# Moving the first attention step of a hybrid trunk into the input projection

### Which function is being tuned?

```python
proj = h @ w_in                      # 1024 -> 3*512 + 3*512 + 8
c = cumsum(log_sigmoid(f_logit + b_f))
# stick-breaking head, per query block
z = qa @ ka.T * scale
log_not = where(strict, log_sigmoid(-z), 0)
rest = cumsum(log_not, reverse=True) - log_not
a_w = where(strict, exp(log_sigmoid(z) + rest), 0)
out_sb = a_w @ va
# forgetting head, per query block
s = qb @ kb.T * scale + c[q] - c[k]
out_fox = softmax(where(causal, s, -inf)) @ vb
return concat(out_sb, out_fox) @ w_out
```

### Which lines change?

The first step's scores are issued inside the last pair of the projection, between its products; its running sums and transposes come before the last pair's fourth product. ScalarE and VectorE do step 0 there too, in place of two splits of output-projection weights into high and low part, which move into steps 5 and 6. The table load of ScalarE comes inside the last pair. The scratch moves to rows 3 and 7 of the projection's operand and to four of V's rows of the first kind; the five transposes of V's second kind go into steps 1 and 2. The second head's Q and K are fetched ahead of V, and the memsets of `head_v` cover only the half that no copy writes.

```diff
-        log1p = spare[0:2]
-        softplus = spare[2:4]
-        weight = spare[4:6]
-        stick = spare[6]
+        log1p = [b0_rows[:, 0, 3, :], spare[0]]
+        softplus = [b0_rows[:, 1, 3, :], spare[1]]
+        weight = [b0_rows[:, 0, 7, :], spare[2]]
+        stick = spare[3]
...
-            sp.wait_ge(vt_even, QT)
-            sp.wait_ge(vt_odd, QT)
-            sp.wait_ge(v_zero, 2)
-            stage_v(0, 0)
-            stage_v(0, 1)
-            sp.wait_ge(unit_done, ph.n0 + QKV)
             sp.wait_ge(aug_ones, 6)
-            stage_qk(0, 1)
+            stage_qk(0, 1, ph.n0 + QKV)
+            for kind in range(2):
+                sp.wait_ge(vt_even, 2 * kind + 3)
+                sp.wait_ge(vt_odd, 3 * kind + 2)
+                for e in range(2):
+                    stage_v(0, e, (kind,))
...
             def pe_step(hp, g, first):
                 v, t = before(hp, g, 3, first), before(hp, g, 1, first)
+                if first and g == 0:
+                    return
                 if first and g == 1:
-                    for r in range(QT, 2 * QT):
-                        turn_v(r)
-
+                    pe.wait_ge(top_second_out, last_p.head + 1)
+                    t = None
                 stick_scores(hp, g)
...
                 if first and g == 1:
-                    pe.wait_ge(vt_even, QT)
-                    pe.wait_ge(vt_odd, QT)
+                    pe.wait_ge(drained, ph.n0 + QKV)
+                    pe.wait_ge(vt_even, 2)
                 fox_scores(hp, g)
+                if first and g == 1:
+                    for r in range(QT, QT + 3):
+                        turn_v(r)
+                elif first and g == 2:
+                    for r in range(QT + 3, 2 * QT):
+                        turn_v(r)
...
+            def first_scores():
+                pe.wait_ge(top_second_out, last_p.head)
+                pe.wait_ge(top_first_out, last_p.head)
+                stick_scores(0, 0)
+                fox_scores(0, 0)
+
+            for p in ph.pairs[:-1]:
+                pair(p, None)
+            pair(last_p, first_scores)
+            turn_v(0)
+            turn_v(1)
+            third(last_p)
+            pe.wait_ge(tri_ready, 1)
+            sticks(0, 0)
+            turn(0, 0)
+            turn_v(2)
+            fourth(last_p)
+            turn_v(3)
+            turn_v(4)
...
                     else:
-                        act.wait_ge(p2_done, p.s + 1)
-                        split(n1, 0)
+                        nc.scalar.preload_act_table_set("natural_log_exp_and_others")
                     u2_copy(ph, p, two)
...
                 else:
-                    act.wait_ge(p7_done, p.s + 1)
-                    split(n1 + 1, 1)
+                    act_log(0, 0)
+                    act.wait_ge(first_zero, 4)
+                    act_probs(0, 0)
                 u4_copy(ph, p, prev)
+                if nxt is None:
+                    act_split(0, 0)
...
+                if first and g > 4 and g < 7:
+                    split(ph.n0 + QKV + g - 5, g - 5)
...
+            dve_scores(0, 0)
+            c22_out(last_p)
+            dve_probs(0, 0)
+            v_turned_out(dve, 0, nc.vector.tensor_copy)
+            c12_out(last_p)
+            fox_turned(0, 0)
...
+                softplus_mask(0, 0)
+                pool.wait_ge(p5_done, ph.pairs[-1].s + 1)
+                nc.gpsimd.memset(v_tok[:, 1, QT - 1, :], 0.0).then_inc(v_pad, 1)
+                pool.wait_ge(v_pad, 2)
+                ones_and_pad(1)
...
-                            nc.gpsimd.memset(head_v[e][:, :, :, :], 0.0).then_inc(v_zero, 1)
+                            nc.gpsimd.memset(head_v[e][:, :, :, HD * (1 - e):HD * (2 - e)], 0.0).then_inc(v_zero, 1)
```

More of the change, by code:

```diff
@@ L175, in trunk @@
         h = sb("h", [P, DK, T])
-        b0_hi = sb("b0_hi", [P, DK, T], F32R)
-        b0_lo = sb("b0_lo", [P, DK, T], F32R)
+        operands = ExitStack()
+        b0_hi = sb("b0_hi", [P, DK, T], F32R, operands)
+        b0_lo = sb("b0_lo", [P, DK, T], F32R, operands)
+        operands.close()
+        b0_rows = sb("b0_rows", [P, 2, DK, T])
         raw_all = sb("raw_all", [P, RING * UNIT])
@@ L260, in trunk @@
             if e == 1:
-                stats = sb("stats", [P, 44], F32, late)[:, 0:12].rearrange("p (a b) -> p a b", a=3)
+                stats = sb("stats", [P, 44], F32, late)[:, 32:44].rearrange("p (a b) -> p a b", a=3)
         v_rows = sb("v_rows", [P, 8, T], F32, late)
@@ L281, in trunk @@
             turned_p.append(c_room[:, at:at + (i + 2) * P].rearrange("p (b q) -> p b q", q=P).bitcast(F32))
-        probs = [qk_room[:, 5 * P:7 * P], spare[7], sq, qk_room[:, 0:5 * P]]
+        probs = [qk_room[:, 5 * P:7 * P], b0_rows[:, 1, 7, :], sq, qk_room[:, 0:5 * P]]
         fg, fg_abs, fg_sum, fg_one = (fg_room[:, i, :] for i in range(4))
@@ L583, in steps, with first_of_all @@
             drain()
+        def first_of_all(hp, g):
+            return isinstance(hp, int) and hp == 0 and g == 0
         def before(hp, g, lag, first):
@@ L591, in v_bank @@
         def v_bank(r):
-            i, bank = {2: (2, 0), 7: (1, 1), 8: (2, 1), 9: (2, 0)}.get(r, (3, r % 2))
+            i, bank = {2: (2, 0), 7: (1, 1)}.get(r, (3, r % 2))
             return psum[i][:, bank, :]
@@ L626, in stage_heads, with stage_qk @@
         def stage_heads(sp, ph, fetch_out):
-            def stage_qk(hp, e):
+            def stage_qk(hp, e, free=None):
                 rows = slice(HD * e, HD * (e + 1))
@@ L643, in stage_qk @@
                 put(sb_kk[e][HD:P, 0:T], part(1, hp + 4))
-                put(fx_qq[e][0:HD, :], part(0, hp + 8))
-                put(fx_qq[e][HD:P, :], part(1, hp + 8))
                 put(fx_qc[e][0:HD, :], part(0, hp + 8))
-                put(fx_kk[e][0:HD, :], part(0, hp + 12))
-                put(fx_kk[e][HD:P, :], part(0, hp + 12))
                 put(fx_kc[e][0:HD, :], part(1, hp + 12))
@@ L651, in stage_qk, with stage_v @@
                 put(fx_kc[e][HD + 2:HD + 4, :], c_dram[2:4, bass.ds(head, 1), :].rearrange("k a t -> (k a) t"))
-            def stage_v(hp, e):
-                for kind in range(2):
+                if free is not None:
+                    sp.wait_ge(unit_done, free)
+                put(fx_qq[e][0:HD, :], part(0, hp + 8))
+                put(fx_qq[e][HD:P, :], part(1, hp + 8))
+                put(fx_kk[e][0:HD, :], part(0, hp + 12))
+                put(fx_kk[e][HD:P, :], part(0, hp + 12))
+            def stage_v(hp, e, kinds=(0, 1)):
+                for kind in kinds:
                     sp.dma_start(head_v[e][:, kind, :, HD * e:HD * (e + 1)],
@@ L707, in attn_pe @@
                     mm.then_inc(fg_mm, 1)
-            for p in ph.pairs:
-                pair(p)
             last_p = ph.pairs[-1]
@@ L723, in turn_v @@
                     pe.wait_ge(vt_even, 1)
[L724 to L727, removed]
+                elif r > 2 and r != 7:
+                    pe.wait_ge(vt_odd, r // 2 - (r == 9)) if r % 2 else pe.wait_ge(vt_even, r // 2)
                 for a in range(4):
@@ L731, in turn_v @@
                 mm.then_inc(vt_turned, 1)
[L733 to L742, removed]
             def stick_scores(hp, g):
@@ L824, in stick_values @@
                     pe.wait_ge(staged_v[e], 32 * hp + 32)
+                    if isinstance(hp, int) and hp == 0:
+                        pe.wait_ge(v_zero, e + 1)
+                if first_of_all(hp, g):
+                    pe.wait_ge(vt_even, QT)
+                    pe.wait_ge(vt_odd, QT)
                 pe.wait_ge(w_masked, c + 1)
@@ L926, in bottom_high, with act_log, act_probs, act_split @@
                     qk_high(p.f + 1)
+            def act_log(hp, g):
+                c = STEPS * hp + g
+                b = log1p[g % 2][:, 0:stick_cols(g)]
+                act.wait_ge(z_done, c + 1)
+                count_ge(act, sp_done, c - 1)
+                nc.scalar.activation(b, z_psum(g)[:, 0:stick_cols(g)], ACT.Abs).then_inc(abs_done, 1)
+                act.wait_ge(abs_done, c + 1)
+                nc.scalar.activation(b, b, ACT.Exp, scale=-1.0).then_inc(exp_done, 1)
+                act.wait_ge(exp_done, c + 1)
+                nc.scalar.activation(b, b, ACT.Ln, bias=1.0).then_inc(ln_done, 1)
+            def act_probs(hp, g):
+                s, c = g % 4, STEPS * hp + g
+                q0, nk = fox_tile(g)
+                act.wait_ge(max_done, c + 1)
+                if s == 0:
+                    act.wait_ge(first_max, 2 * hp + g // 4 + 1)
+                count_ge(act, p_turned, c - 1)
+                nc.scalar.activation(probs[s][:, 0:nk], s_psum(g)[:, 0:nk], ACT.Exp, bias=stats[:, g % 2, 0:1],
+                                     accum_out=stats[:, g % 2, 1:2]).then_inc(p_exp, 1)
+                if s == 0:
+                    nc.scalar.activation(first_probs[0:META, :], s_psum(g)[0:META, FIRST_S:FIRST_S + META], ACT.Exp,
```

(85 more changed lines are left out.)

### What did one profiled run look like?

One profiled execution on the slowest core, in us unless ns is written; L12 is line 12 of the kernel. 1 busy time (PEld: TensorE's weight loads), 2 busy tenths in 40 slices (PEclk: granted clock), 3 DMA queues, 4 the chain that ended last, 5 costly groups with the idle time before them and its releaser, 6 DMA issues.

```text
span 1792.2 us, 34401 instructions
## 1 busy us (share of the span) xinstructions
PE 1763.3 (98%) x13692; PEld 1706.6 (95%) x13692; DVE 1412.9 (79%) x2020; ACT 942.0 (53%) x1554; POOL 65.1 (4%) x168
## 2 busy tenths in 40 slices
PE   8999999999989999999999999999999999999998
PEld 8999999999978889999999999999999988899997
DVE  6857998789968866956998789569987688499975
ACT  5534655565547754543655545336555445256555
POOL 0000000001112200200000000000000000000000
PEclk9999999999989999999999999999999999999999
DMA  5242433326554412333333233333332323244332
GB/s 163 78 128 83 117 96 97 105 86 203 157 159 119 134 55 72 95 107 91 109 95 111 80 104 94 109 95 95 105 109 78 100 59 106 83 118 116 97 92 74
DMA packets 335157, 187.07 MB, mean 104 GB/s; under 512 B 18976, under 2 KB 325728, under 8 KB 335008
## 3 DMA queue, kind: packets, MB, share of 16 engines
q1 hardware_dynamic: 331568, 175.63, 35.1%
q0 software_dynamic: 2608, 8.72, 1.3%
q10 hardware_dynamic: 832, 0.62, 0.1%
HBM read 171.51 MB, written 10.82 MB: 102 GB/s over the span
## 4 chain that ended last, share of the span: by engine, by line
PE 84%; DVE 8%; issue 3%; ACT 2%; DMA 1%; SPq 1%; POOL 0%; DVEq 0%; ACTq 0%; POOLq 0%
PE pair L2521 47%; PE pair L2493 17%; PE pair L2462 8%; PE pair L2853 4%; PE pair L842 1%; PE pair L2508 1%; PE pair L2695 1%; PE pair L826 1%; DVE w_lo L1939 1%; PE pair L2782 1%; DVE w_lo L1955 1%; PE pair L2728 1%; ACT w_hi L1457 1%; PE pair L773 1%; PE pair L788 0%
## 5 line engine op out<-in xcount | busy, mean ns | idle before, releaser
L2521 PE MATMUL pair<-b_hi,w_hi 128*128 128x264 f32 (+1 forms) x1464 | 416.8, 285 | 6.1 <-ACT qkv_parts L1640 2.7
L2521 PE MATMUL pair<-b_hi,w_lo 128*128 128x264 f32 (+1 forms) x1464 | 414.8, 283 | 0.0
L2521 PE MATMUL pair<-b_lo,w_hi 128*128 128x264 f32 (+1 forms) x1464 | 414.6, 283 | 0.0
L2521 PEld LDWEIGHTS pair<-b_hi,w_hi 128*128 128x128 f32 x1464 | 275.8, 188 | 8.9 <-ACT qkv_parts L1640 4.0
L2521 PEld LDWEIGHTS pair<-b_lo,w_hi 128*128 128x128 f32 x1464 | 276.0, 189 | 0.0
L2521 PEld LDWEIGHTS pair<-b_hi,w_lo 128*128 128x128 f32 x1464 | 275.5, 188 | 0.0
L1457 ACT ACTIVATE w_hi<-sums_w 128x1024 fp32r<-128x1024 f32 x188 | 198.5, 1056 | 100.7 <-PE pair L2521 57.6
L1457 ACT ACTIVATE w_hi<-raw_all 128x1024 fp32r<-128x1024 f32 (+1 forms) x188 | 159.0, 846 | 146.8 <-PE pair L2521 106.3
L2521 PE MATMUL pair<-blocks_hi,w_hi 128*128 128x264 f32 (+1 forms) x816 | 231.7, 284 | 0.8 <-ACT parts L1640 0.8
L2521 PE MATMUL pair<-blocks_hi,w_lo 128*128 128x264 f32 (+1 forms) x816 | 231.2, 283 | 0.0
L2521 PE MATMUL pair<-blocks_lo,w_hi 128*128 128x264 f32 (+1 forms) x816 | 231.2, 283 | 0.0
(11 more groups left out here) (329 smaller groups left out, 3827.1 us busy)
## 6 DMA issues: line engine op xcount, KB each, us to landing
raw_all<-in_w_ffn_in SPq DMA_DIRECT2D x173, 512.0 KB, 4.1
raw_all<-in_w_ffn_out SPq DMA_DIRECT2D x64, 512.0 KB, 4.2
raw_all<-in_w_ffn_out SPq DMA_DIRECT2D x32, 384.0 KB, 3.6
raw_all<-in_w_attn_in SPq DMA_DIRECT2D x24, 512.0 KB, 4.4
qk_dram<-qk_hi POOLq DMA_DIRECT2D x16, 264.0 KB, 4.0
qk_dram<-qk_lo POOLq DMA_DIRECT2D x16, 264.0 KB, 2.9
raw_all<-in_w_attn_out SPq DMA_DIRECT2D x8, 512.0 KB, 4.9
head_v<-v_tok SPq DMA_DIRECT2D x16, 160.0 KB, 2.6
```

The lines of the kernel that those rows point to most:

```text
L2521: mm = nc.tensor.matmul(dst, w[slot][:, c0 + kk * P:c0 + (kk + 1) * P], rhs(v, kk), start=(fresh and kk == 0 and w is w_hi and v == 0), st ...
```

### How fast was the old version?

| what | value |
| --- | --- |
| median of 3 runs | 1795.39 us (1792.53 to 1795.54) |
| profiled execution, its own time | 1794.07 us |
| its span | 1792.2 us |
| granted TensorE clock, mean | 0.996 |
| TensorE busy | 1763.3 us (98%) |
| VectorE busy | 1412.9 us (79%) |
| ScalarE busy | 942.0 us (53%) |
| GpSimd busy | 65.1 us (4%) |

### What was expected?

TensorE was taken to bound nearly the whole kernel except the start of attention. Gains of 4.8 + 1.5 less 0.9 us for the splits gave 5.4 us, so 1795.4 - 5.4 = 1790.0 us, range 1786.5 to 1794.0 us.

### Faster or slower?

New time over old: 0.9977, so close to no change.

The changed kernel takes 1789.89 us in the median of 11 runs (1786.77 to 1794.26), the kernel before 1794.11 us (1792.53 to 1795.54). The ratio is 0.9977, 95% interval 0.9968 to 0.9985: 4.2 us faster. The profiled execution has a span of 1787.9 us.

What follows compares the result with a forecast made beforehand.

Steps and rivals of the forecast that it cites:

- Step 4 would start near 527 us, 4.8 us earlier, its operands landed.: Start of attention: step 4 begins near 527 us instead of 531.84, with operands landed; 4.8 us gained.
- the work of steps 1 to 3: Start of attention: these steps need about 12.5 to 13.5 us, VectorE being the tight engine.
- The move ahead of step 0's scores: Before attention: step 0's TensorE work, about 2.2 us, moves ahead of 511.9, so step 1 starts near 514.1.
- Steps 4 to 7 would take 15.6 us at full clock, and 0.9 us more for the moved splits.: Attention steps 4 to 7: 15.6 us instead of 17.1, 1.5 us gained; moved splits cost 0.9 us.
- The splits' price would be on VectorE.: Attention steps 5 and 6: each moved split costs VectorE 1.22 us, little slack; 0.9 us for both.
- With fewer gaps the clock stays high.: Attention steps 4 to 7: fewer gaps keep the clock high, about 15.6 us instead of 17.1, 1.5 us gained.
- The danger: copies inside the last pair come late, and TensorE idles there, 1800 us.: Projection's last pair: step 0's chain and table load delay copies, TensorE idles, loses clock, near 1800 us; slower 0.08.

### Why was the prediction right in its time and wrong in its parts?

The main cause of the gain is the order in which SyncE's queue issues its transfers. The second head's Q and K used to stand behind V's copies, and step 4 (the first step of attention that uses them) waited 2.71 us for the last of them. With this order changed alone, the kernel before went from 1794.77 to 1788.39 us (ratio 0.9969, 0.9957 to 0.9981); the whole change had a ratio of 0.9977 in its first measurement and of 0.9957 on that chip. With the whole change but the old order, it took 1798.42 us and waited 8.58 us at step 4: slower than before. The early first step gives something only with the new order: there it brought step 4 forward from 528.26 to 524.81 us, and the two moved splits and falls of the clock took most of that back.

*The time, 1790.0 us, range 1786.5 to 1794.0.* Measured 1789.89 us. Five later runs of the same kernel had a median of 1786.33 us, just outside the range. That the first total came so close is luck: in the trace step 4 came 7.0 us early where I had 4.8 us, steps 4 to 7 gained 0.8 us where I had 0.6 us after the splits, and steps 8 to 15, where I had nothing, lost 3.8 us.

*Step 4 would start near 527 us, 4.8 us earlier, its operands landed.* The operands were there, and the step started at 524.81 us, 7.0 us earlier. I had the work of steps 1 to 3 as 12.5 to 13.5 us; it took 11.05 us (513.76 to 524.81 us) at full clock. The move ahead of step 0's scores was sized well: step 1 started at 513.76 us, forecast 514.1 us. In a second trace of the same kernel with the clock down from 521 us on, step 4 started at 527.52 us; so 2.7 us of this term hang on the clock.

*Steps 4 to 7 would take 15.6 us at full clock, and 0.9 us more for the moved splits.* The base is really 14.7 us: that is what they took with the splits cut to 32 columns, and also with only the fetch order changed. I had taken it from the next four steps. These have as many products with V (28 of one kind in both), but also three output copies on ScalarE, 1.37 us together, that steps 4 to 7 lack; that the copies are the reason for the longer time is not shown. The splits cost 1.6 us (16.3 against 14.7 us, both at clock 1.00) and about 0.5 us more in steps 8 to 11 (16.1 against 15.6 us, both at 1.00), so 2.2 us at full clock and not 0.9 us.

*The splits' price would be on VectorE.* This was half of it. With ScalarE's half cut and VectorE's whole, steps 6 and 7 took 0.8 us and steps 8 to 11 1.3 us more than with both cut, all at full clock, and TensorE waited 1.02 us for a copy that stood behind the split on VectorE. But the step failed in giving ScalarE's half no price. With VectorE's half cut and ScalarE's whole, steps 4 to 7 still took 15.9 us at full clock, so 1.2 of the 1.6 us remain with ScalarE's half. I looked only at VectorE's slack; but ScalarE's split of 1.05 us stands in its queue ahead of the next step's softplus chain, whose first operation started 1.62 us after the start of the second score product instead of 0.80 us. The Trainium skill says under "TensorE: Matmul & The Clock Gate", Part 1, that ScalarE's and VectorE's queues are strictly first in, first out. The trace agrees in the order: the softplus started at 534.10 us, behind the split that had started at 533.16 us, and only 0.11 us ahead of the end of its record.

*With fewer gaps the clock stays high.* This is the step that failed most. Up to step 8 the first trace shows 1.00. Then steps 8 to 11 took 17.8 us and steps 12 to 15 16.8 us, at 0.90 each, where the same steps take 15.6 and 15.2 us at full clock in the kernel before: 3.8 us lost in a part of the kernel that the change hardly touches, of which about 0.5 us is the splits' own. The second trace of the same program lost its clock in steps 3 to 5 and again in steps 12 to 15 instead. With the splits cut to 32 columns the clock was full from 513 to 569 us, and the kernel took 1783.72 us, 11.1 us less than before, where the changed kernel on the same chip was 8.4 us faster and in its first measurement 4.2 us. That difference is the splits and the falls of the clock.

How much of that is chance? The 16 runs of the changed kernel lie between 1785.62 and 1794.26 us, and those with one half of the splits left in between 1785.17 and 1793.99 us. The 5 runs with both splits small lie within 1.9 us, the 6 with the fetch order alone within 1.7 us. The record shows run by run that the spread is the clock. The changed kernel's four runs with a mean clock of 0.999 took 1785.62 to 1786.77 us, its six with 0.997 took 1789.56 to 1790.57 us, its two with 0.994 took 1793.76 and 1794.26 us. The splits are the rest: at 0.999 the kernel with small splits took 1783.52 to 1783.72 us, about 2.6 us less at the same clock, and 2.6 us is also the difference of the medians on the same chip. So of the 6.2 us between 1783.72 and 1789.89 us some 2.6 us are the price of the splits and some 3.6 us falls of the clock.

Whether the splits make the falls more frequent stays open. For it speaks that steps 8 to 15 show falls in the four traces with at least one half of the splits whole and the new fetch order, and in none of the other four, one of which, the one with the old fetch order, has both splits whole. Against it: that same trace, and the fall at 521 us in the second trace, which lies ahead of the splits and can't be their effect; it also stands in the kernel before and in the one with only the fetch order changed, at 520.5 and 521.7 us. Three of the five later runs of the changed kernel had a mean clock of 0.999 and one of the first 11; with 5 runs the narrow spread of the small splits may in part be luck too.

*The danger: copies inside the last pair come late, and TensorE idles there, 1800 us.* It did not happen. TensorE waited for nothing inside the last pair, and from 503.90 to 512.90 us it was busy all 9.00 us. The table load cost 1.28 us of ScalarE at 500.96 us, and the next copy began at 502.70 us, released by TensorE. The Trainium skill, "ScalarE: Activation LUTs", section "What ACT_TABLE_LOAD costs", gives about 1283 ns for the load, with which the trace agrees.

### What carries over to other kernels?

When a step waits for the last of many transfers, look first at the order of issue on that queue: here 14 fetches of about 0.6 us each stood behind 4 copies that were needed later and were themselves held until 518.80 us, and reordering them gave 6.4 us for a visible wait of 2.71 us, since the clock had also gone down in that wait. Work moved off a full stretch is not free where it lands even if every engine shows slack there: the two splits cost 2.2 us at full clock, and either engine's half alone most of that. Ask in front of which chain each half will stand in its engine's queue. Time such a change often enough to see its spread, compare more than one trace, and compare single runs at the same mean clock, before a loss far from the edit is explained by the edit.

### What did the runs show of the hardware?

TensorE's clock fell behind gaps of about one microsecond or less in some executions. In the second trace of the changed kernel it went down after waits of 0.55 and 1.06 us at step 3, and the window from 525 to 530 us has the granted clock at 0.50, which is 1.2 GHz, with TensorE busy all 5.00 us. The Trainium skill, "TensorE: Matmul & The Clock Gate", Part 1, names two levels, 1.2 and 2.4 GHz; the windows at 0.50 and at 1.00 agree, and those between hold some of each (cut into pieces of 0.2 us, the traces from 500 to 650 us show 0.50 and 1.00 but for the piece in which it changes). In the first trace the same waits (0.55 and 1.04 us) passed at full clock:

```profile
519.51 0.50 PE L746 MATMUL pair<-sb_qq,sb_kk 128*128 128x512 f32 x1 [0.55 <-ACT v_rows L1066]
521.30 0.50 PE L766 MATMUL pair<-fx_kk,fx_qq 128*128 128x512 f32 x1 [1.04 <-DVE c_room L1312]
```

And in the second trace:

```profile
519.40 0.50 PE L746 MATMUL pair<-sb_qq,sb_kk 128*128 128x512 f32 x1 [0.55 <-ACT v_rows L1066]
521.18 0.79 PE L766 MATMUL pair<-fx_kk,fx_qq 128*128 128x512 f32 x1 [1.06 <-DVE c_room L1312]
```

The same product takes 0.50 us in one and 0.79 us in the other. Step 12 has the same picture behind a still shorter wait, first in the changed kernel and then in the one with small splits:

```profile
561.41 0.79 PE L781 MATMUL pair<-qk_hi,tri_r 128*128 128x512 f32 x1 [0.31 <-DVE qk_lo L1290]
...
556.89 0.50 PE L781 MATMUL pair<-qk_hi,tri_r 128*128 128x512 f32 x1 [0.31 <-DVE qk_lo L1290]
```

I had not expected one program, with the same gaps, to keep its clock in one execution and lose it in the next.
